# A hybrid decoder layer on eight cores: four warm-up matmuls, an alternating order of the first weights, wider latent matmuls, and expert row 0 gathered on the top keys

## The chip, the cores and the metric

The kernel runs on the 8 cores of one Trainium2 chip. A core has TensorE (PE, with its weight loader PEld), VectorE (DVE), ScalarE (ACT), GpSimd (POOL), SyncE (SP) and 16 DMA engines. The metric is the device time in microseconds of the slowest core. The cores don't talk to each other: each computes 64 of the 512 output positions, reads all weights itself and repeats what it needs of the keys.

## The reference

One layer for x of 512 x 1024 in float32, with 16 meta tokens in front.

```python
hn = rms_norm(h, norm1_g[l])
p = jnp.einsum('bld,df->blf', hn, w_in[l])          # c_q 256, c_kv 128, k_rope 32, three gates of 512
attn = mla_attention(c_q, c_kv, k_rope, ...)         # 8 heads, causal
conv = short_conv(b_gate, c_gate, u, conv_w[l], conv_b[l])
h = h + concat(rms_norm(attn), rms_norm(conv)) @ w_out[l]
h = h + peer_ffn(rms_norm(h, norm2_g[l]), ...)
y = rms_norm(h, final_g)

# peer_ffn, for every position and each of 8 heads
v1, i1 = lax.top_k(s1, 16); v2, i2 = lax.top_k(s2, 16)   # scores against two sets of 128 keys
best, flat = lax.top_k(v1[:, None] + v2[None, :], 16)
expert = i1[flat // 16] * 128 + i2[flat % 16]
out = sum(softmax(best) * gelu(u[expert] @ x) * v[expert])
```

The best sum of two sorted lists is always the sum of their first entries.

## The kernel before

**Front.** SP issues the loads in one fixed order: for each k of eight a piece of x and a piece of `w_first` (c_q, c_kv and k_rope columns together), then the convolution's weights `w_conv` in twelve pieces, `w_uq`, `w_uk`, `w_uv`, `w_out[1]`; after the query's matmuls (`q_done`) `w_out[0]`, keys and the search's first weights `wq[0]`; after the gates (`gates_done` 2) `wq[1..3]`. PE starts with WARM_UP matmuls on zeros (its line in the listing shows only `junk`), then runs eight k of the first weights. Each k has a narrow part (the 64 own positions against 256 query columns, output partitions 0 to 63 of a bank, and the last 64 positions against 160 columns, output partitions 64 to 127 of another) and a wide part (four tiles of 128 positions against 160 columns). k waits for `x_ready` (VectorE multiplies x by its gain) and for its weights.

**Attention.** Keys stay in their latent form of 128 columns. A pair of heads has its 2 x 64 queries side by side: 128 columns of `q_lat`, `pT` and `o_lat`. PE's order is written out by hand: scores and transposed probabilities of the four pairs between pieces of the gates' matmuls; then, for each pair i, c_nat times probabilities (four tiles of 128 keys and one of 16 meta rows) into `lat_bank(i)`, which is bank(3, 0) for even i and bank(0, 1) for odd. After the first of them `turn_gates(1)` transposes the second gates, on which VectorE finishes the convolution (`mixed`, `mixed_g`, `mix_ready`). ScalarE copies each result to `o_lat` (`lat_ready`). `out_conv` multiplies by w_out[1] and waits for `mix_ready`; the eight matmuls by w_uv wait for all of `o_lat`.

**Search and experts.** `search(p)` forms the queries of two heads (128 partitions: 2 heads x 64 positions), transposes them and scores both key sets. VectorE's `choose(p)` takes the eight best of each set, their 64 sums, the eight best of those, turns places into expert numbers (`look_up`), then does the next eight. Each number names a row of 8 KB (u and v together). POOL gathers with an indirect DMA 128 rows at a time, one for each partition: 64 gathers of 1 MB, in a ring of SLOTS = 14. A gather n waits for `chosen` at each eighth row and, from 14 on, until row n - 14 has been added (`v_added`). VectorE takes the dot product of each landed row (L1071), ScalarE the gelu and a diagonal matrix, PE adds the weighted v part into PSUM. Most matmuls are recorded under L339, the helper `mm`, and most activations under L649. A float32 matmul shows as two records.

Of the kernel before, what the change touches and what calls it, by code (L numbers as in the profile page):

```python
# [19 lines left out]
T = 512  # L20
META = 16
L = T + META
TOK = T // CORES
HALO = 2
# [20 lines left out]
PART_D = HALF_D // 2  # L45
WARM_UP = 2
FIRST = QL + KVL + ROPE
# [44 lines left out]
def build_program(nc):  # L92
# [19 lines left out]
    with ctx:  # L112
# [123 lines left out]
        def sem(name):  # L236
            return ctx.enter_context(nc.semaphore(name))
# [41 lines left out]
            sem("query_done"), sem("query_ready"), sem("query_turned"), sem("queryT_ready"), sem("keys_scored"), sem("scores_read"))  # L279
        chosen, gate_exp = sem("chosen"), sem("gate_exp")  # L280

# [52 lines left out]
        def _(pe):  # L334
# [3 lines left out]
            def mm(out, lhsT, rhs, start, stop):  # L338
                return nc.tensor.matmul(out, lhsT, rhs, start=start, stop=stop)  # L339
# [10 lines left out]
            for k in range(KD):  # L350
                pe.wait_ge(x_ready, k + 1)
                pe.wait_ge(wfirst_loaded[k], 16)
                last = mm(bank(1, 0)[0:TOK, 0:QL], x[:, k, HALO:OWN], w_first[:, k, 0:QL], k == 0, k == KD - 1)
                if k == KD - 1:
                    last.then_inc(cq_done, 1)
                mm(bank(2, 1)[MT:128, 0:KVL + ROPE], x[:, k, T:XPAD], w_first[:, k, QL:], k == 0, k == KD - 1)
                for t in range(KTILES - 1):
                    to = bank(0, t // 3)[:, (t % 3) * (KVL + ROPE):(t % 3 + 1) * (KVL + ROPE)]
                    last = mm(to, x[:, k, 128 * t:128 * (t + 1)], w_first[:, k, QL:], k == 0 and t % 3 == 0, k == KD - 1 and t >= 2)
            last.then_inc(kv_done, 1)  # L360
# [132 lines left out]

            for i in range(PAIRS):
                pe.wait_ge(pT_ready, i + 1)
                if i == 0:
                    pe.wait_ge(z_ready, 1)
                if i == 1:
                    pe.wait_ge(max_ready, 3)
                if i >= 2:  # L500
                    pe.wait_ge(lat_ready, i - 1)
                cols = slice(128 * i, 128 * (i + 1))
                for t in range(4):
                    mm(lat_bank(i)[:, 0:128], c_nat[:, t, :], pT[:, t, cols], t == 0, False)
                mm(lat_bank(i)[:, 0:128], c_nat[meta, 4, :], pT_meta[meta, cols], False, True).then_inc(lat_done, 1)
                if i == 0:
                    turn_gates(1)
# [21 lines left out]
            pe.wait_ge(wuv_loaded, 16)  # L529
            pe.wait_ge(lat_ready, PAIRS)  # L530
            for h in range(HEADS):
# [115 lines left out]
        def _(sc):  # L647
# [76 lines left out]
            copy_turned(3)  # L724
            for i in range(PAIRS):
                sc.wait_ge(lat_done, i + 1)
                act(o_lat[:, 128 * i:128 * (i + 1)], lat_bank(i)[:, 0:128], ACT.Copy, scale=small[:, V_GKV:V_GKV + 1]).then_inc(lat_ready, 1)
            for n in range(2):
# [68 lines left out]
        @block.gpsimd  # L797
        def _(pool):
            for n in range(ROWS):
                p, j = row_at(n)  # L800
                if j % PART == 0:
                    pool.wait_ge(chosen, n // PART + 1)
                if n >= SLOTS:
                    pool.wait_ge(v_added, n - SLOTS + 1)
                nc.gpsimd.indirect_dma_start(ring[:, n % SLOTS, :], None, experts_d,  # L805
                                             bass.IndirectOffsetOnAxis(ap=expert[:, p, j:j + 1], axis=0)).then_inc(row_loaded[n % SLOTS], 16)

        @block.vector
        def _(dve):
# [195 lines left out]

            def look_up(p, part, n, rank):

                ranks = iota[:, 0:n].unsqueeze(1).unsqueeze(1).broadcast_to([128, PART, 2, n])
                chain(V.tensor_tensor(hit[:, :, :, 0:n], rank.unsqueeze(3).broadcast_to([128, PART, 2, n]), ranks, ALU.is_equal))
                chain(V.tensor_tensor(hit[:, :, :, 0:n], hit[:, :, :, 0:n], topi_f[:, :, 0:n].unsqueeze(1).broadcast_to([128, PART, 2, n]), ALU.mult))  # L1010
                with nc.allow_low_precision(reason="whole numbers below NK * NK, of which all but two terms are zero"):
                    V.tensor_reduce(expert[:, p, part], hit[:, :, :, 0:n], AX.XY, ALU.add).then_inc(chosen, 1)

# [5 lines left out]
            def choose(p):  # L1019
# [7 lines left out]
                V.tensor_scalar(topi_f[:, 0, first], topi[:, 0, first], float(NK), None, ALU.mult)  # L1027
                chain(last)
                chain(V.tensor_copy(topi_f[:, 1, first], topi[:, 1, first]))
                chain(next8(cand[:, 0:PART * PART], best[:, p, first], flat[:, :]))  # L1030
                V.tensor_scalar(digit[:, 0], flat[:, :], 3, None, ALU.logical_shift_right)
                chain(V.tensor_scalar(digit[:, 1], flat[:, :], 7, None, ALU.bitwise_and))
                look_up(p, first, PART, digit[:, 0:2].rearrange("p s k -> p k s"))
                V.tensor_scalar(neg_best[:, p:p + 1], best[:, p, 0:1], -1.0, None, ALU.mult)
# [142 lines left out]
```

## Time and profile before

| | us |
|---|---|
| median of 3 runs | 306.44 |
| the runs | 306.86, 303.35, 306.44 |
| the profiled execution's own time | 303.24 |
| its span on the slowest core (core 6) | 301.4 |
| spans of the eight cores | 297.5 to 301.4 |
| busy: PE, DVE, ACT, POOL | 169.3, 152.9, 66.6, 60.9 |
| moved by DMA on a core | 92.42 MB, of which 67.11 MB by the gathers |

The profile is of one execution; times in it count from the span's start. The span leaves out 1.8 us of the execution's time. A busy share over the whole span is a mean of stages with different limits, so the stages are read by windows. The DMA share is the mean over 16 engines.

### The profile page before, as it was taken

The numbers are of one execution on the slowest core, as the hardware profiler recorded it, in microseconds if no ns is written. First come the engines' busy times: TensorE is split into PE (matmuls) and PEld (weight loads), VectorE is DVE, ScalarE is ACT, GpSimd is POOL, SyncE is SP. The second block draws the span as 40 slices with busy tenths as digits, with TensorE's granted clock in tenths as the row PEclk, the third lists the DMA queues.
The fourth block names the chain that finished last, engine by engine and source line by source line (L and its number), as shares of the span: only waits on it lengthen the run. The fifth ranks groups of instructions, "written<-read, shape, count | busy, mean of one in ns | idle before, by whom it ended". The sixth has DMA issues, their size and how long they took to land.

```text
span 301.4 us, 2981 instructions; the slowest of 8 cores (297.5 to 301.4 us)
## 1 busy us (share of the span) xinstructions
PE 169.3 (56%) x1008; PEld 83.0 (28%) x1008; DVE 152.9 (51%) x455; ACT 66.6 (22%) x176; POOL 60.9 (20%) x68
## 2 busy tenths in 40 slices
PE   6997999999891002960980660290091066019553
PEld 2773455475660001340360210120030021002211
DVE  2545266534397934344993895534434334343351
ACT  2335226611212202010223330200020030020124
POOL 0000000000057400630550261063044026102000
PEclk9999999999998555895796595588578559558795
DMA  7999999999859999999999999999999999999940
GB/s 128 283 298 295 314 320 333 333 334 337 304 149 256 321 344 335 336 336 336 337 328 341 339 334 339 334 323 335 341 341 336 345 322 326 347 333 331 342 165 35
DMA packets 15651, 92.42 MB, mean 307 GB/s; under 512 B 2066, under 2 KB 3474, under 8 KB 6676
## 3 DMA queue, kind: packets, MB, share of 16 engines
q0 software_dynamic: 9216, 67.11, 66.5%
q1 hardware_dynamic: 6420, 25.12, 26.5%
q8 instruction: 8, 0.13, 0.2%
q14 instruction: 7, 0.06, 0.0%
HBM read 91.96 MB, written 0.26 MB: 306 GB/s over the span
## 4 chain that ended last, share of the span: by engine, by line
DMA 56%; PE 25%; DVE 5%; SPq 5%; issue 3%; POOL 3%; ACT 2%; DVEq 0%; POOLq 0%
DMA ring<-experts,expert 51%; PE Q L339 22%; DMA w_conv<-w_conv 5%; DVE ring L1071 3%; POOL ring L805 3%; SPq L295 2%; SPq L294 2%; ACT w_diag L649 1%; ACT acts L649 1%; PE Q L476 1%; DVE weight L1079 1%; SPq L302 1%; PE Q L400 0%; SPq L297 0%; PE Q L554 0%
## 5 line engine op out<-in xcount | busy, mean ns | idle before, releaser
L339 PE MATMUL Q<-ring,w_diag 128*64 128x512 f32 x256 | 73.1, 730 | 119.2 <-ACT w_diag L649 119.2
L1071 DVE CUSTOM_DVE_ANT_0 ring<-ring,Q 128x1024 f32<-128x1024 f32 x64 | 77.3, 1220 | 89.0 <-DMA ring<-experts,expert 88.8
L805 POOL DMA_INDIRECT ring<-experts,expert x64 | 60.7, 948 | 213.4 <-PE Q L339 117.6
L339 PEld LDWEIGHTS Q<-ring,w_diag 128*64 128x64 f32 x256 | 23.4, 168 | 166.0 <-issue 166.0
L649 ACT ACTIVATE acts<-dots,ss 128x8 f32<-128x8 f32 (+3 forms) x11 | 3.3, 299 | 121.4 <-DVEq L1074 121.4
L649 ACT ACTIVATE w_diag<-small_t,weight 128x64 f32<-128x64 f32 x64 | 18.0, 339 | 18.7 <-PE Q L339 15.2
L339 PE MATMUL Q<-w_conv,x 128*32 128x512 f32 (+1 forms) x96 | 18.9, 603 | 1.7 <-DMA w_conv<-w_conv 1.6
L339 PE MATMUL Q<-w_first_t,x 128*128 128x160 f32 (+2 forms) x96 | 16.6, 353 | 1.5 <-DMA w_first_t<-w_first 1.5
L339 PE MATMUL Q<-wq,hT 128*64 128x128 f32 x256 | 17.0, 277 | 0.0
L339 PEld LDWEIGHTS Q<-wq,hT 128*64 128x64 f32 x256 | 13.9, 137 | 3.5 <-issue 2.5
L339 PEld LDWEIGHTS Q<-w_first_t,x 128*128 128x128 f32 (+1 forms) x96 | 11.6, 186 | 7.8 <-issue 6.7
L649 ACT ACT_TABLE_LOAD x10 | 12.8, 1283 | 0.9 <-PEq L1172 0.7
L835 DVE TENSOR_SCALAR x<-x,small_t 128x528 f32<-128x528 f32 x8 | 4.0, 495 | 11.0 <-ACT sq L649 11.0
L649 ACT ACTIVATE sq<-x 128x528 f32<-128x528 f32 x8 | 5.1, 642 | 13.3 <-DMA x<-x_cols 13.3
L649 ACT ACTIVATE q_sb<-Q,ss 128x128 f32<-128x128 f32 x8 | 2.9, 367 | 20.7 <-PE Q L339 20.7
L339 PEld LDWEIGHTS Q<-w_conv,x 128*32 128x32 f32 (+1 forms) x96 | 4.8, 118 | 9.4 <-DMA w_conv<-w_conv 4.8
L1071 DVE DVE_READ_ACCUMULATOR2_ANT dots<- 128x1 f32 x64 | 5.3, 82 | 0.0
L1003 DVE MAX8 topv<-Q 128x8 f32<-128x128 f32 x8 | 2.3, 291 | 4.9 <-PE Q L339 4.9
L339 PE MATMUL Q<-keys_t,qT 128*128 128x128 f32 x16 | 3.9, 326 | 1.5 <-ACT qT L649 1.5
L649 ACT ACTIVATE probs<-shifted,row_neg 128x528 f32<-128x528 f32 x4 | 2.9, 735 | 7.7 <-DVE row_neg L913 7.7
L1079 DVE SCALAR_TENSOR_TENSOR weight<-acts,gate_inv,gate 128x8 f32<-128x8 f32 (+3 forms) x11 | 2.5, 224 | 4.3 <-ACT acts L649 4.3
L339 PE MATMUL Q<-junk 128*128 128x512 f32 x4 | 3.8, 1101 | 1.5 <-DVE junk L823 1.5
(183 smaller groups left out, 173.9 us busy)
## 6 DMA issues: line engine op xcount, KB each, us to landing
wq<-w_query SPq DMA_DIRECT2D x4, 2048.0 KB, 25.7
w_conv<-w_conv SPq DMA_DIRECT2D x12, 512.0 KB, 17.2
x<-x_cols SPq DMA_DIRECT2D x8, 264.0 KB, 7.9
w_out_conv<-w_out SPq DMA_DIRECT2D x1, 2048.0 KB, 24.6
w_out_att<-w_out SPq DMA_DIRECT2D x1, 2048.0 KB, 26.5
w_first_t<-w_first SPq DMA_DIRECT2D x8, 208.0 KB, 7.7
ring<-experts,expert POOLq DMA_INDIRECT x64, 22.6
w_uq_t<-w_uq SPq DMA_DIRECT2D x1, 768.0 KB, 15.1
```

The source lines that it names most:

```text
L294: sp.dma_start(x[:, k, 0:L], x_d[:, k, :]).then_inc(x_loaded[k], 16)
L295: sp.dma_start(w_first[:, k, :], wfirst_d[:, k, :]).then_inc(wfirst_loaded[k], 16)
L302: sp.dma_start(w_conv[n][:, ks, :], wconv_d[n][:, ks, :]).then_inc(wconv_loaded[n][h], 16)
L339: return nc.tensor.matmul(out, lhsT, rhs, start=start, stop=stop)
L476: nc.tensor.transpose(bank(2, 0)[:, 128 * t:128 * (t + 1)], probs[:, i % 2, 128 * t:128 * (t + 1)], ident)
L649: return nc.scalar.activation(to, src, f, **kw)
L805: nc.gpsimd.indirect_dma_start(ring[:, n % SLOTS, :], None, experts_d, bass.IndirectOffsetOnAxis(ap=expert[:, p, j:j + 1], axis=0)).then_i ...
L835: V.tensor_scalar(x[:, k, 0:L], x[:, k, 0:L], vec(V_G1, k), None, ALU.mult).then_inc(x_ready, 1)
L1003: chain(V.max(vals, values))
L1071: V.tensor_tensor_reduce(out=ring[:, i % SLOTS, 0:D], in0=ring[:, i % SLOTS, 0:D], in1=Q[0][:, :], scale=1.0, scalar=0.0, op0=ALU.mult, op ...
L1079: V.scalar_tensor_tensor(weight[:, p, part], acts[:, p, part], gate_inv[:, p:p + 1], gate[:, p, part], ALU.mult, ALU.mult).then_inc(weight ...
```

## The change

- `WARM_UP` is 4, was 2.
- In each odd k of the first weights the narrow part comes first, in each even k the wide part: two narrow parts, then two wide parts follow each other.
- c_nat times probabilities is done for two pairs at once, 256 columns: two groups of five matmuls, not four, with two copies to `o_lat`. The first waits for the second pair's probabilities (`pT_ready` 2) and `z_ready`, the second for the fourth pair's and `max_ready` 3. `turn_gates(1)` still follows the first group. No wait on `lat_ready` is left between the groups, as each uses its own bank once.
- In `choose(0)` one instruction on VectorE writes expert number 0 from the first key of each set, before the sums are searched; POOL's gather 0 waits for that (`top_chosen`), gather 1 for `chosen`. `look_up` then leaves column 0 of that list alone.

```diff
-WARM_UP = 2
+WARM_UP = 4
@@ first weights
-                last = mm(bank(1, 0)[0:TOK, 0:QL], x[:, k, HALO:OWN], w_first[:, k, 0:QL], k == 0, k == KD - 1)
-                if k == KD - 1:
-                    last.then_inc(cq_done, 1)
-                mm(bank(2, 1)[MT:128, 0:KVL + ROPE], x[:, k, T:XPAD], w_first[:, k, QL:], k == 0, k == KD - 1)
-                for t in range(KTILES - 1):
-                    to = bank(0, t // 3)[:, (t % 3) * (KVL + ROPE):(t % 3 + 1) * (KVL + ROPE)]
-                    last = mm(to, x[:, k, 128 * t:128 * (t + 1)], w_first[:, k, QL:], k == 0 and t % 3 == 0, k == KD - 1 and t >= 2)
+                for narrow in (k % 2 == 1, k % 2 == 0):
+                    if narrow:
+                        last = mm(bank(1, 0)[0:TOK, 0:QL], x[:, k, HALO:OWN], w_first[:, k, 0:QL], k == 0, k == KD - 1)
+                        if k == KD - 1:
+                            last.then_inc(cq_done, 1)
+                        mm(bank(2, 1)[MT:128, 0:KVL + ROPE], x[:, k, T:XPAD], w_first[:, k, QL:], k == 0, k == KD - 1)
+                        continue
+                    for t in range(KTILES - 1):
+                        to = bank(0, t // 3)[:, (t % 3) * (KVL + ROPE):(t % 3 + 1) * (KVL + ROPE)]
+                        last = mm(to, x[:, k, 128 * t:128 * (t + 1)], w_first[:, k, QL:], k == 0 and t % 3 == 0, k == KD - 1 and t >= 2)
@@ c_nat times probabilities
-            for i in range(PAIRS):
-                pe.wait_ge(pT_ready, i + 1)
+            for i in range(PAIRS // 2):
+                pe.wait_ge(pT_ready, 2 * i + 2)
                 if i == 0:
                     pe.wait_ge(z_ready, 1)
-                if i == 1:
+                else:
                     pe.wait_ge(max_ready, 3)
-                if i >= 2:
-                    pe.wait_ge(lat_ready, i - 1)
-                cols = slice(128 * i, 128 * (i + 1))
+                cols = slice(256 * i, 256 * (i + 1))
                 for t in range(4):
-                    mm(lat_bank(i)[:, 0:128], c_nat[:, t, :], pT[:, t, cols], t == 0, False)
-                mm(lat_bank(i)[:, 0:128], c_nat[meta, 4, :], pT_meta[meta, cols], False, True).then_inc(lat_done, 1)
+                    mm(lat_bank(i)[:, 0:256], c_nat[:, t, :], pT[:, t, cols], t == 0, False)
+                mm(lat_bank(i)[:, 0:256], c_nat[meta, 4, :], pT_meta[meta, cols], False, True).then_inc(lat_done, 1)
...
-            pe.wait_ge(lat_ready, PAIRS)
+            pe.wait_ge(lat_ready, PAIRS // 2)
@@ ScalarE
-            for i in range(PAIRS):
+            for i in range(PAIRS // 2):
                 sc.wait_ge(lat_done, i + 1)
-                act(o_lat[:, 128 * i:128 * (i + 1)], lat_bank(i)[:, 0:128], ACT.Copy, scale=small[:, V_GKV:V_GKV + 1]).then_inc(lat_ready, 1)
+                act(o_lat[:, 256 * i:256 * (i + 1)], lat_bank(i)[:, 0:256], ACT.Copy, scale=small[:, V_GKV:V_GKV + 1]).then_inc(lat_ready, 1)
@@ POOL
-                if j % PART == 0:
+                if n == 0:
+                    pool.wait_ge(top_chosen, 1)
+                elif n == 1 or j % PART == 0:
                     pool.wait_ge(chosen, n // PART + 1)
@@ VectorE, look_up and choose
-                    V.tensor_reduce(expert[:, p, part], hit[:, :, :, 0:n], AX.XY, ALU.add).then_inc(chosen, 1)
+                    V.tensor_reduce(expert[:, p, part.start + known:part.stop], hit[:, known:, :, 0:n], AX.XY, ALU.add).then_inc(chosen, 1)
...
                 V.tensor_scalar(topi_f[:, 0, first], topi[:, 0, first], float(NK), None, ALU.mult)
                 chain(last)
+                if p == 0:
+                    with nc.allow_low_precision(reason="whole numbers below NK * NK"):
+                        V.scalar_tensor_tensor(expert[:, p, 0:1], topi[:, 0, 0:1], float(NK), topi[:, 1, 0:1], ALU.mult, ALU.add).then_inc(top_chosen, 1)
                 chain(V.tensor_copy(topi_f[:, 1, first], topi[:, 1, first]))
...
-                look_up(p, first, PART, digit[:, 0:2].rearrange("p s k -> p k s"))
+                look_up(p, first, PART, digit[:, 0:2].rearrange("p s k -> p k s"), 1 if p == 0 else 0)
```

## Rows read from the trace of the kernel before

**Rows 1.** The page, part 4: shares of the chain that ended last.
```profile
DMA 56%; PE 25%; DVE 5%; SPq 5%; issue 3%; POOL 3%; ACT 2%; DVEq 0%; POOLq 0%
```

**Rows 2.** Windows, core 6: stretch, busy us (instructions) by engine, clock, DMA share, GB/s.
```profile
66.00:81.00 15.00, 14.11 (x146) 8.44 (x142) 4.98 (x15) 3.12 (x11) 0.00 (x0) 1.00 0.98 333
81.00:87.00 6.00, 5.91 (x68) 4.05 (x70) 4.89 (x31) 0.64 (x2) 1.97 (x2) 1.00 0.27 108
87.00:96.00 9.00, 3.98 (x46) 2.77 (x42) 7.30 (x40) 2.97 (x7) 6.60 (x8) 0.96 0.96 248
96.00:292.00 196.00, 80.67 (x390) 31.77 (x392) 100.45 (x261) 30.85 (x92) 52.09 (x55) 0.70 0.98 332
```

**Rows 3.** Chain of waits, core 6: start, length, what. Dot products of rows 7 and 63.
```profile
116.19 1.22 DVE ring L1071
...
291.99 1.22 DVE ring L1071
```

**Rows 4.** Timeline of POOL, first gather of core 5, then of core 6.
```profile
83.15 1.07 POOL L805 DMA_INDIRECT ring<-experts,expert  x1 [82.70 <-DVE expert L1012]
...
84.72 1.07 POOL L805 DMA_INDIRECT ring<-experts,expert  x1 [84.28 <-DVE expert L1012]
```

**Rows 5.** Spans and mean granted TensorE clock of the cores.
```profile
core 5: 297.5 us, clock 0.794
core 6: 301.4 us, clock 0.788
```

**Rows 6.** Windows of one microsecond, core 5, columns as in rows 2.
```profile
87.00:88.00 1.00, 1.00 (x12) 0.71 (x14) 0.90 (x5) 0.28 (x1) 0.85 (x1) 1.00 1.04 434
```

**Rows 7.** Timeline, core 6, PE and PEld: start, length, instruction, [idle before <- releaser].
```profile
1.49 3.78 PE L339 MATMUL Q<-junk 128*128 128x512 f32 x4 [1.49 <-DVE junk L823]
...
19.53 0.20 PEld L339 LDWEIGHTS Q<-w_first_t,x 128*64 128x64 f32 x4 [0.17 <-issue]
...
21.39 0.20 PEld L339 LDWEIGHTS Q<-w_first_t,x 128*64 128x64 f32 x4 [0.17 <-DVE x L835]
...
40.08 0.19 PEld L339 LDWEIGHTS Q<-w_conv,x 128*64 128x64 f32 x2 [0.40 <-DMA w_conv<-w_conv]
```

**Rows 8.** Chain of waits, core 6, the wait in the front.
```profile
16.43 13.98 DMA w_conv<-w_conv
```

**Rows 9.** Timeline, core 6: fourth pair's scores, and the matmul that follows them.
```profile
50.90 1.16 PE L339 MATMUL Q<-cT,q_lat 128*128 128x264 f32 x4
...
52.22 2.78 PE L339 MATMUL Q<-w_conv,x 128*32 128x512 f32 x24
```

**Rows 10.** Timeline, core 6, around c_nat times probabilities.
```profile
59.33 1.16 PE L339 MATMUL Q<-pT,c_nat 128*128 128x128 f32 x8
...
60.42 0.48 PE L339 MATMUL Q<-pT_meta,c_nat 16*128 16x128 f32 x2
...
60.84 0.66 PE L400 MATMUL Q<-small_t,gates 128*128 128x128 f32 x4
...
63.29 0.42 DVE L964 TENSOR_TENSOR mixed_g<-mixed,small_t 128x256 f32<-128x256 f32 x1
...
65.74 1.94 PE L339 MATMUL Q<-w_out_conv,mixed_g 128*64 128x512 f32 x8
```

**Rows 11.** wq, core 6: first issue, first matmul, and landing times of all four.
```profile
38.71 0.35 SPq L324 DMA_DIRECT2D wq<-w_query  x1
...
74.09 1.09 PE L339 MATMUL Q<-wq,hT 128*64 128x128 f32 x16
...
DMA to landing us min/median/max: 17.3/25.7/31.1
```

**Rows 12.** Timeline of DVE, core 6, in the first choice of experts.
```profile
82.36 0.16 DVE L1027 TENSOR_SCALAR topi_f<-topi 128x8 f32<-128x8 uint32 x1
82.43 0.16 DVE L1029 CAST topi_f<-topi 128x8 f32<-128x8 uint32 x1
...
84.16 0.29 DVE L1012 TENSOR_REDUCE expert<-hit 128x8 uint32<-128x128 f32 x1
```

More of the change, by code:

```diff
@@ L279, in build_program @@
             sem("query_done"), sem("query_ready"), sem("query_turned"), sem("queryT_ready"), sem("keys_scored"), sem("scores_read"))
-        chosen, gate_exp = sem("chosen"), sem("gate_exp")
+        top_chosen, chosen, gate_exp = sem("top_chosen"), sem("chosen"), sem("gate_exp")
         u_dotted, part_dotted, gelu_ready, weight_ready, diag_ready, v_added = (
@@ L1004, in next8, with look_up @@
                 return V.max_index(idx, vals, values)
-            def look_up(p, part, n, rank):
+            def look_up(p, part, n, rank, known=0):
                 ranks = iota[:, 0:n].unsqueeze(1).unsqueeze(1).broadcast_to([128, PART, 2, n])
```

## Prediction

> **What bounds the kernel now.** I read the page's shares of the chain that ended last first: DMA holds 56% of it and PE 25% [rows 1]. Then the windows of the slowest core, because a share over 301 us mixes stages. They show three stretches. Up to 81 us the DMA engines are full (share 0.98, 333 GB/s) while PE is also nearly full (14.11 of 15 us). From 81 to 87 us the DMA share is 0.27 and 108 GB/s. From 87 to 96 us the share is back at 0.96 but brings only 248 GB/s, and from 96 us to the end it is 0.98 and 332 GB/s [rows 2]. In that last stretch PE works 81 of 196 us and VectorE 100, so neither sets the pace. The chain of waits gives the pace of the rows: the dot product of row 7 starts at 116.19 and that of row 63 at 291.99, so 175.80 / 56 = 3.14 us a row of 1 MB [rows 3]. Nothing the diff does to compute after 96 us could matter, and it does nothing there.
>
> So the time is: the moment at which the stream of 64 gathers starts, plus 64 rows at 3.14 us, plus a tail of 301.4 - 292.0 = 9.4 us that the diff leaves alone. What can be won is the hole between the last weights and the first rows. At the pace of the last stretch, 81:87 lacks 6 * (1 - 108 / 332) = 4.0 us of stream, and 87:96 lacks 9 * (1 - 248 / 332) = 2.3 us.
>
> That an earlier start is kept to the end can be read between cores. Core 5 issues its first gather at 83.15, core 6 at 84.72; their spans are 297.5 and 301.4. Over all eight cores the order is looser (the one that starts last does not end last), but the difference does not vanish on the way [rows 4, 5]. Core 5 also draws 434 GB/s for one microsecond right after its start, above the 332 of the long stretch [rows 6]. The engines can thus move more than they get later, and the pace of 3.14 us comes from something shared and not from one engine's work. The HBM Reference page of the Trainium skill (section Specifications) gives some 358 GB/s for each core of a pair that share an HBM domain. The 332 here lies under it; a sum by 358 would put a row at 2.9 us, and the measured 3.14 is used.
>
> **Four warm-up matmuls, and narrow first for odd k.** Two warm-ups are 4 records of 512 columns and 3.78 us with the last one's way through the array [rows 7]. By the later 0.22 us for 264 columns [rows 9] four would take 4 * 0.43 = 1.7, so they run at about half that pace, that of the lower of the clock's two levels. Two more add 1.7 to 3.4 us, and k = 0 can be pushed back by no more than that. The alternating order cuts the changes between a 64-column and a 128-column tile from 15 to 8 over the eight k. One k takes 21.39 - 19.53 = 1.86 us [rows 7]; the columns alone are 256 beside 160 in the narrow part and four times 160 in the wide one, 0.43 + 1.07 = 1.50 by the 0.22, so a change costs 0.18 and the largest gain is 7 * 0.18 = 1.3 us. But PE waits for x of k = 7 at 21.39 in any case, and what is gained before it is lost in that wait. A loss is caught too: the chain runs through a wait for w_conv from 16.43 to 30.41 [rows 8], and the weight loader waits again at 40.08 for the next piece [rows 7]. I cost both edits at 0. They would come to between -1.3 and +3.4 us were that cover gone. SP's loads of w_out_att and wq[0] wait for the query's matmuls, which stand behind the wait for w_conv themselves, so no transfer moves.
>
> **c_nat times probabilities, two pairs at once.** From the wait at 40.08 to the first search PE is the chain, so this counts. Before: 8 records at 59.33 give way to the meta rows at 60.42, which give way to the gate transposes at 60.84. A pair costs 1.09 + 0.41 = 1.50 us, four 6.0, and w_out_conv begins at 65.74 [rows 10]. A record takes 1.09 / 8 = 0.136 us. At 264 columns six records of the same weight width take 52.22 - 50.90 = 1.32, 0.22 each [rows 9], so 128 columns need only 0.107, and the rest is the weight load, which each record waits for. With 256 columns a record is thus some 0.215: 8 * 0.215 + 2 * 0.215 = 2.15 us for two pairs, 4.3 for four; with 0.1 more for each meta record 4.7. Below, PE is free for w_out_conv 1.3 to 1.7 us earlier. But the gate transposes now follow a group of 2.15 to 2.35 instead of 1.50, so they and VectorE's convolution tail come 0.65 to 0.85 later: mixed_g is written at 63.29 + 0.42 = 63.71 now, at 64.4 to 64.6 then, and out_conv waits for it (mix_ready). PE goes on at 64.45 to 64.6 in place of 65.74. I take **1.2 us**. The bounds are 0 (a 256-column record at twice 0.136) and 1.3. ScalarE's two copies of 256 columns need some 0.1 us more than those of 128; two out_conv blocks (1.3 us) lie over the last one. The second group starts at some 61.9 and waits for the fourth pair's probabilities; ScalarE copies those behind the transposes that precede 59.33, while the first group runs. Next in line is wq[0]: the longest landing of wq is 31.1 us after its issue; SP issues wq[0] at 38.7, so it is in by 69.8, against a first query matmul at 74.09 - 1.2 = 72.9 [rows 11]. That cover is 3 us.
>
> **Row 0 gathered on the top keys.** Before, the first gather starts at 84.72, 0.27 us after the reduction that writes `expert` (84.16 to 84.45). Now a single scalar_tensor_tensor goes in between the two conversions at 82.36 and 82.43. It starts at 82.43, takes some 0.17, and gives 82.60 + 0.27 = 82.87 for POOL, 1.85 us earlier [rows 4, 12]. It needs no wait of its own. It delays what stands behind it on VectorE by one step, 82.43 - 82.36 = 0.07 us, and the reduction over seven columns instead of eight gives back less than that. POOL is done with row 0 at 82.87 + 1.07 = 83.94, before row 1's list is ready at 84.52; row 1 goes where row 0 went, 84.8. Nothing else waits on POOL's queue and the row's slot is empty. So the stream starts 1.85 us earlier with a row whose 1 MB needs 3.14 us at the late pace: it has enough bytes to bridge the 1.9 us until row 1. I take **1.85 us**. The bounds: 0, if the bytes of row 0 get their time from the tail of wq[3], and 3.14 - 0.07 = 3.07, if row 0 is entirely through before row 1 starts, so that row 1 stands where row 0 stood.
>
> **The sum.** 1.2 + 1.85 - 0 = 3.05 us off the profiled run of 303.24 (span 301.4 and 1.8 around it), so 300.2 there. The median of the three runs shown is 306.44, with one at 303.35 beside it; the profiled run lies 3.2 below the median. I put the forecast on the median: 306.44 - 3.05 = **303.4 us**. Both levels are in the range.
>
> **Rivals.**
> - *The last engine's tail decides.* The hole is a mean over 16 engines: at a share of 0.27 over 81:87 some carry wq[3] on while others are idle. If the stream can go no faster than the engine that finishes its weights last, row 0's pieces on it only queue, and so does the gain of PE: 306.4 to 305.2, I write 305.6. The page DMA: Bandwidth & Descriptors of the Trainium skill (Queues, rings and completion order) says that an engine takes turns between its queues packet by packet, which is how this would come about. For it: that share. Against it: the 434 GB/s of core 5, by which an engine that is behind can catch up. Chance 0.18.
> - *Row 0 fits wholly into the hole.* 3.07 + 1.2 = 4.3 us: 302.1. For it: 4.0 us of stream are missing in 81:87. Against it: by the sum only 1.9 us lie between the two issues. Chance 0.15.
> - *PE gains nothing.* If the wide records cost twice the narrow, or the wait for mixed_g takes all of the 1.2, only 1.85 remain: 304.6. Against: the 264-column rows. Chance 0.12.
> - *Slower: the pace of the gathers.* One mechanism, in 96:292: eight cores that now start closer to the weights' tail and to each other share the memory differently, and a row takes longer. With 63 rows, 3.05 / 63 = 0.048 us more a row, 3.14 to 3.19, takes all of the gain; at 3.21 the time is 307.8. For it: the runs of one kernel already lie 3.5 us apart, and only this stretch is long enough to hide that. Against: the diff touches nothing there. Chance 0.10.
>
> **How the numbers follow.** The forecast has 0.45, its own range 302.4 to 304.4 on the level of the median. The range over the cases goes from 299.2 (the second rival on the level of the profiled run, 298.9, all but reached) to 306.3 (PE and row 0 near their lower bounds on the median's level). About 2 in 10 lie outside, most of it in the last rival and in the tail rival at its end. Some 2% is what a measurement of this kernel tells from no change, 6.1 us here: no case gives that by itself, and only a run on the lower level against the median gets there. Faster 0.10, within 2% 0.87, slower 0.03.
>
> **What would show it.** In the new profile: w_out_conv 1.2 us earlier against the wide group, with a short wait for VectorE in front of it; wide records near 0.215; the first gather 1.85 + 1.2 us earlier (about 81.7 on the slowest core) and the second at about 83.6; the chain's wait for w_conv at the same place whatever the warm-up does; the dot product of row 7 some 3 us earlier (113.1) and the same 3.14 us a row after it. The prediction is wrong if the second gather's time has moved but row 7 has not (the tail rival), if row 7 has moved by over 4 us, if the pace leaves 3.11 to 3.17, or if k = 0 comes so late that the chain no longer runs through w_conv.

## The result, and the profile after

The changed kernel takes 302.51 us (median of 13 runs) beside 304.15 us for the kernel before on the same chip, also 13 runs: a ratio of **0.9942 [0.9923, 0.9961]**, 0.6% less. A second comparison gave 0.9926 [0.9887, 0.9965] (e11 below). That is within 2%, as forecast. But the forecast was 3.05 us off 306.44, 1.0%, and what came is 0.6% (0.4 to 0.8%), about 1.8 us. The level 303.4 was met in part by luck, because the comparison's runs of before lie 2.3 us under the median that was shown. (The ratios here and below leave out executions in which one die ran slower at a lower clock, so they can differ a little from the quotient of two medians.)

The profiled execution took 301.89 us. Cores 0 to 3 sit on one die of the chip, cores 4 to 7 on the other. Spans and granted clock of its cores, from the view of the cores:

```profile
core 0: 299.0 us, clock 0.760
core 1: 300.1 us, clock 0.757
core 2: 296.6 us, clock 0.752
core 3: 299.5 us, clock 0.762
core 4: 294.8 us, clock 0.795
core 5: 297.3 us, clock 0.776
core 6: 295.5 us, clock 0.760
core 7: 297.8 us, clock 0.764
```

Core 6, which was the slowest [rows 5], lost 5.9 us. The slowest is now core 1, and cores 0 to 3 are together slower than cores 4 to 7. The page is that of core 1; its chain and its GB/s in 40 slices of 7.5 us:

```profile
GB/s 140 291 290 290 316 330 322 323 347 339 304 302 307 325 341 339 345 193 278 322 331 340 339 325 342 341 325 325 346 331 344 330 335 321 344 342 339 327 214 35
...
DMA 41%; PE 27%; DVE 10%; another core or an unknown queue 10%; SPq 5%; ACT 4%; issue 3%; POOL 0%; DVEq 0%; POOLq 0%
```

A tenth of this chain is "another core or an unknown queue", time in which the trace names no instruction as the one waited for. [Rows 1] have no such part, but they are of core 6, and the change did not bring it: in the trace of before the chain of core 1 has 14% of it and 35% DMA, and after the change the chain of core 6 still has none and 56% DMA. The hole at 81 us (slices 11 and 12) is nearly closed, but a hole stands at slices 18 and 19, from 127.5 to 142.5 us: 193 and 278 GB/s (283 and 296 on core 1 before).

First what went as foreseen, on core 6. The windows, columns as in [rows 2]:

```profile
81.00:87.00 6.00, 6.00 (x79) 4.09 (x73) 5.44 (x36) 0.96 (x2) 3.90 (x4) 1.00 0.77 273
87.00:96.00 9.00, 2.80 (x24) 1.72 (x22) 7.36 (x43) 2.60 (x6) 6.63 (x8) 0.76 0.97 269
96.00:292.00 196.00, 93.47 (x398) 36.16 (x398) 101.17 (x256) 33.56 (x98) 49.95 (x53) 0.66 0.96 325
```

81:87 carries 273 GB/s, not 108. (The last window is lower than before only because core 6 is done with its gathers at 287.) The chain of core 6, beside [rows 3] and [rows 8]:

```profile
15.71 15.00 DMA w_conv<-w_conv
...
111.90 1.22 DVE ring L1077
...
286.99 1.22 DVE ring L1077
```

Row 7's dot product is 4.3 us earlier, 111.90 for 116.19, and 175.09 / 56 = 3.13 us a row follow. POOL's first two gathers there, beside [rows 4], issued at 81.60 and 83.50:

```profile
81.60 1.08 POOL L808 DMA_INDIRECT ring<-experts,expert  x1 [81.15 <-DVE expert L1034]
83.50 0.94 POOL L808 DMA_INDIRECT ring<-experts,expert  x1 [0.82 <-DVE expert L1015]
```

Over all eight cores the first gather moved from a mean of 84.29 to 81.22, 3.07 us; 3.05 was forecast. The second is at 83.12. Its list is what before gave the first gather, so work ahead of the list brought 84.29 - 83.12 = 1.17 us, and row 0's own shortcut 83.12 - 81.22 = 1.90.

The wide group on core 6, PE and one row of VectorE, beside [rows 10]:

```profile
58.90 1.99 PE L339 MATMUL Q<-pT,c_nat 128*128 128x256 f32 x8
60.82 0.69 PE L339 MATMUL Q<-pT_meta,c_nat 16*128 16x256 f32 x2
61.44 0.66 PE L403 MATMUL Q<-small_t,gates 128*128 128x128 f32 x4
61.94 1.89 PE L339 MATMUL Q<-pT,c_nat 128*128 128x256 f32 x8
63.76 0.69 PE L339 MATMUL Q<-pT_meta,c_nat 16*128 16x256 f32 x2
64.47 1.94 PE L339 MATMUL Q<-w_out_conv,mixed_g 128*64 128x512 f32 x8
...
63.90 0.42 DVE L967 TENSOR_TENSOR mixed_g<-mixed,small_t 128x256 f32<-128x256 f32 x1
```

From the group's start to w_out_conv it is 64.47 - 58.90 = 5.57 us, where it was 6.41: 0.84 less. Over the eight cores the mean is 5.58 for 6.41, and in every later run of either form it is 5.57 to 5.58 or 6.40 to 6.41. So this edit is worth **0.83 us**, not 1.2. mixed_g is written at 64.32, just ahead of the 64.47: PE hardly waits for it. A wide record takes 1.92 / 8 = 0.24 us and a wide meta record 0.31.

The front: four warm-ups last 5.26 us and the first weights' matmul starts at 7.18.

```profile
1.49 5.26 PE L339 MATMUL Q<-junk 128*128 128x512 f32 x8 [1.49 <-DVE junk L826]
7.18 1.90 PE L339 MATMUL Q<-w_first_t,x 128*128 128x160 f32 x12 [0.43 <-DMA w_first_t<-w_first]
```

Over the cores that matmul starts 0.5 us later than before (7.53 for 7.02), and on core 6 the chain's wait for w_conv still ends at 30.71 (30.41 before).

Now cores 0 to 3, where semaphore increments of TensorE reach ScalarE late. In the rows `remote` stands where the trace names no instruction that ended the wait. ScalarE on core 1 (two rows), then on core 6 (one), at the second search's first query; then the pieces of core 1 on VectorE: the first eight best of the second choice, the first dot product; then POOL's gather of row 14:

```profile
94.85 0.37 ACT L650 ACTIVATE q_sb<-Q,ss 128x128 f32<-128x128 f32 x1 [10.47 <-remote]
102.27 0.28 ACT L650 ACTIVATE qT<-Q 128x128 f32<-128x128 f32 x1 [7.05 <-remote]
...
86.22 0.37 ACT L650 ACTIVATE q_sb<-Q,ss 128x128 f32<-128x128 f32 x1 [1.31 <-PE Q L339]
```

```profile
103.43 0.30 DVE L1006 MAX8 topv<-Q 128x8 f32<-128x128 f32 x1 [14.87 <-PE Q L339]
...
115.97 1.22 DVE L1077 CUSTOM_DVE_ANT_0 ring<-ring,Q 128x1024 f32<-128x1024 f32 x1
...
128.62 0.93 POOL L808 DMA_INDIRECT ring<-experts,expert  x1 [30.05 <-PE Q L339]
```

On core 1 the query's activation waits 10.47 us and the one after it 7.05, on core 6 1.31. PE's matmuls that carry the two increments are recorded at 85.38 and 95.32, and the increments arrive at 94.83 and 102.24. So the second choice gets its first scores at 103.4, and VectorE, which does `choose(1)` ahead of all dot products, starts row 0's at 115.97, though row 7 has landed at 111.04. The eight dot products follow back to back, the GELU, the weights, PE's sum, and only then is a slot free and row 14 issued: 128.62. The last bytes of row 13 land at 129.22, so the ring of 14 has run all but dry. Windows of core 1:

```profile
120.00:126.00 6.00, 0.00 (x0) 0.00 (x0) 5.57 (x12) 0.42 (x2) 0.00 (x0) 0.50 0.98 337
126.00:132.00 6.00, 5.63 (x16) 1.93 (x18) 6.00 (x11) 2.12 (x8) 1.93 (x3) 0.60 0.53 173
...
142.00:290.00 148.00, 75.63 (x301) 27.76 (x299) 76.03 (x200) 25.29 (x76) 39.52 (x42) 0.68 0.99 333
```

126:132 lacks 6 * (1 - 173 / 333) = 2.9 us of stream. The same wait was in the trace of before, on core 3, the second slowest by 0.1 us:

```profile
95.21 0.37 ACT L649 ACTIVATE q_sb<-Q,ss 128x128 f32<-128x128 f32 x1 [8.81 <-remote]
...
131.75 0.93 POOL L805 DMA_INDIRECT ring<-experts,expert  x1 [29.97 <-PE Q L339]
```

There row 13 lands at 133.51, so the ring still had 1.8 us in hand. The change brings rows 0 to 13 about 3 us earlier, but the late increment does not move as far (the first dot product of cores 0 to 3 starts at a mean of 117.24 before and 115.58 after, 1.7 us), and the margin shrinks.

### The profile page after: what moved, and what is told of

It reads as the page before. It is cut to its first block, busy times and chain, and to the rows that moved or that the text cites. A ratio compares the mean times of both kernels' runs of the same rounds, so it can differ in the third digit from the quotient of the medians.

```text
span 300.1 us, 2946 instructions; the slowest of 8 cores (294.8 to 300.1 us)
## 1 busy us (share of the span) xinstructions
PE 179.6 (60%) x992; PEld 86.9 (29%) x992; DVE 152.0 (51%) x456; ACT 66.1 (22%) x174; POOL 60.6 (20%) x68
## 4 chain that ended last, share of the span: by engine, by line
DMA 41%; PE 27%; DVE 10%; another core or an unknown queue 10%; SPq 5%; ACT 4%; issue 3%; POOL 0%; DVEq 0%; POOLq 0%
DMA ring<-experts,expert 37%; PE Q L339 24%; DVE ring L1077 5%; DMA w_conv<-w_conv 4%; SPq L294 2%; SPq L295 2%; ACT w_diag L650 1%; SPq L302 1%; PE Q L479 1%; ACT acts L650 1%; PE Q L586 1%; DVE weight L1085 1%; ACT q_sb L650 1%; PE Q L403 0%
## 5 line engine op out<-in xcount | busy, mean ns | idle before, releaser
L339 PE MATMUL Q<-ring,w_diag 128*64 128x512 f32 x256 | 79.0, 780 | 91.8 <-ACT w_diag L650 91.7
L1077 DVE CUSTOM_DVE_ANT_0 ring<-ring,Q 128x1024 f32<-128x1024 f32 x64 | 76.5, 1219 | 71.2 <-DMA ring<-experts,expert 71.0
L339 PEld LDWEIGHTS Q<-ring,w_diag 128*64 128x64 f32 x256 | 24.5, 175 | 143.5 <-issue 143.5
L650 ACT ACTIVATE w_diag<-small_t,weight 128x64 f32<-128x64 f32 x64 | 18.1, 340 | 19.6 <-PE Q L339 16.2
L339 PE MATMUL Q<-wq,hT 128*64 128x128 f32 x256 | 20.4, 303 | 1.4 <-issue 1.4
L339 PEld LDWEIGHTS Q<-wq,hT 128*64 128x64 f32 x256 | 16.2, 151 | 6.1 <-issue 5.2
L339 PE MATMUL Q<-w_first_t,x 128*128 128x160 f32 (+2 forms) x96 | 14.6, 325 | 1.2 <-DVE x L838 0.6
L586 PE MATMUL Q<-small_t,q_sb 128*128 128x128 f32 x8 | 3.0, 380 | 11.9 <-issue 8.8
L339 PE MATMUL Q<-keys_t,qT 128*128 128x128 f32 x16 | 5.0, 406 | 7.2 <-ACT qT L650 7.2
L339 PE MATMUL Q<-junk 128*128 128x512 f32 x8 | 6.5, 988 | 1.5 <-DVE junk L826 1.5
L339 PEld LDWEIGHTS Q<-keys_t,qT 128*128 128x128 f32 x16 | 3.1, 244 | 9.2 <-ACT qT L650 8.8
```

Of the source, the lines that this page charges most:

```text
L586: nc.tensor.transpose(bank(3, 0)[:, 128 * side:128 * (side + 1)], q_sb[:, side, :], ident).then_inc(query_turned, 1)
L650: return nc.scalar.activation(to, src, f, **kw)
L1077: V.tensor_tensor_reduce(out=ring[:, i % SLOTS, 0:D], in0=ring[:, i % SLOTS, 0:D], in1=Q[0][:, :], scale=1.0, scalar=0.0, op0=ALU.mult, op ...
```

## The experiments

Twelve runs in three groups, each group on one chip. The theory: the change wins 3.05 us at the first gather, and a second hole, behind `choose(1)` on the die where TensorE's increments come late, gives part of it back. Rivals: the parts are not worth what the sum says; the gathers' pace suffers from shared memory.

**The parts alone.** e1: the kernel before with only the wide groups. e2 and again e9: only row 0's gather on the top keys. e3: only the four warm-ups and the alternating order. The diffs are those parts of the change.

> Only c_nat times probabilities for two pairs at once. Theory (second hole): PE comes free for w_out_conv about 1.1 us earlier than before and the first gather starts 1.1 us earlier on every core; on cores 4 to 7 that is kept to the last row, on cores 0 to 3 it is mostly lost, as their second choice of experts ends near 115 us whatever happens before it, so the ring of 14 rows is processed no earlier. Slowest core 0.2 to 0.8 us faster, ratio 0.998. Rival (pace): all cores keep 1.1 us, unless a row takes longer than 3.14 us on all of them alike. Ratio 0.996 or no change.

> Only row 0 gathered on the top keys. First gather 1.85 us earlier, second at its place plus 0.07. Theory (second hole): cores 4 to 7 end 1 to 2 us earlier, cores 0 to 3 by less than 1, since their rows 0 to 7 wait for the late choice. Ratio 0.996 to 0.998. Rival (tail of the weights): row 7 lands no earlier on any core, ratio 1.000.

> Only the four warm-up matmuls and the alternating order of the first weights. All theories: the chain still runs through the wait for w_conv, the first gather moves by less than 0.3 us, ratio 1.000 within 0.002. If the ratio is under 0.998 the step that costed these edits at nothing was wrong.

e1: **0.9966 [0.9942, 0.9991]**, the first gather at a mean of 81.72, where e3, which has neither the wide groups nor the early row, has 82.98 on the same chip: 1.26 us, of which 0.83 in the groups themselves. Its time fits the rival of the expectation (0.996, all cores keep the gain) better than the theory (0.998, the die with the late increments keeps little): that die gained 1.2 us and the other 0.4 (table below). e3: **1.001 [0.997, 1.005]**: the front is worth nothing, as priced. e2 gave no ratio (301.81 us in 6 runs, beside 301.41), though its first gather is at 81.10, 1.88 before e3's. It was timed once more:

> Row 0's early gather alone, without the warm-up, the narrow matmuls and the wide groups, timed again since the first comparison gave no ratio. By the term of the sum alone: 1.85 us, 0.6%, so 0.994. By the second hole on one die, which gave back about half of the whole change's saving there: about 1.0 us, 0.9965. If the early row is worth nothing: 1.000.

e9: **0.9948 [0.9919, 0.9977]**. The full 0.994 and the half (0.9965) both lie in the interval; no effect does not. So neither single part, timed alone, shows that the second hole gives anything back.

**Without the front, and the change again.** e10 is the changed kernel without its two edits at the front, e11 the changed kernel itself, on the chip of e9.

> The changed kernel without its two edits at the front (two warm-up matmuls again, every k of the first weights wide). The prediction costs these edits at nothing: the same time as the changed kernel, 0.994 of before. If they carried part of the gain, this one is nearer to 1 than the changed kernel beside it; if they cost something (their run alone gave 1.001 [0.997, 1.005]), it is faster by up to 0.3%.

> The changed kernel, unaltered, on the same chip as the others of this group, as their common measure: 0.994 of before. Profile: first gather issued at a mean of about 81.2 us or a little less, a stall of 7 to 16 us of the second search's query activation on the four cores of one die, and there a pace of 3.16 to 3.21 us a row from row 7 to row 63 against 3.13 on the other die.

e10: **0.9912 [0.9885, 0.9940]**; e11: **0.9926 [0.9887, 0.9965]**. The front carries no part of the gain; a cost of it up to 0.3% isn't excluded. The stall is on cores 0 to 3 once more, 6.3 to 10.5 us at the first activation. The pace part of e11's expectation was wrong: from the landing of row 7 to that of row 63 it is 3.16 to 3.20 us a row on those cores, but 3.15 to 3.19 on the others too.

**Dot products first.** e4 and again e12: the changed kernel with the first eight rows served before the second choice; e5: the same order in the kernel before.

```diff
@@ ScalarE
             gate_of(0)
-            gate_of(1)
             for n in range(len(GROUPS)):
-                if n in (2, 3):
+                if n in (1, 2, 3):
                     gate_of(n)
@@ VectorE
             choose(0)
-            choose(1)
             invert_gate(0)
-            invert_gate(1)
             dve.wait_ge(x2_done, 1)
             for n in range(len(GROUPS)):
                 dot_rows(n)
-                if n in (3, 4):
+                if n in (2, 3, 4):
                     invert_gate(n - 1)
                 weigh(n)
-                if n in (1, 2):
+                if n in (0, 1, 2):
                     choose(n + 1)
```

> The changed kernel, with the dot products, gelu and weights of rows 0 to 7 ahead of the second choice of experts on VectorE (ScalarE's second gate follows its third query). Nothing is left out. Theory (second hole): on cores 0 to 3 the dot product of row 7 no longer starts near 124 but as the row lands, near 112; row 14 is issued near 115 instead of 128, the dip of the DMA share there goes away, and these cores end 2 to 3 us earlier; cores 4 to 7 hardly move. Slowest core 1.5 to 3 us faster than the changed kernel, ratio to the kernel before near 0.987. Rival (pace of the shared memory): cores 0 to 3 keep their time within 0.5 us, ratio 0.994 as the changed kernel.

> The kernel before, with only the order on VectorE changed: the dot products, GELU and weights of rows 0 to 7 stand ahead of the expert choice of the second half of the tokens. With the run that has the change and this order (0.9858 [0.9825, 0.9891] of before) and the change alone (0.9942 [0.9923, 0.9961]) it makes a square of four. Theory (the change saves about 3.05 us at its first gather, and on cores 0 to 3 the wait of rows 0 to 7 behind the second choice gives half of it back): once that wait is gone in both, the change is worth its whole 3.05 us, 1.0%, so this kernel is at 0.9858 + 0.0101 = 0.996 of before, about 300.2 us beside 301.4. Rival (the loss has another place, later in the row loop, and the new order is worth the same with and without the change): 0.9858 / 0.9942 = 0.9916, about 298.9 us. Profile: row 0's gather is issued where it is before (within 0.5 us); GELU of rows 0 to 7 ends about 8 us earlier than before on cores 0 to 3; pace of rows 7 to 63 is 3.10 to 3.13 us.

> The changed kernel with the dot products, GELU and weights of rows 0 to 7 ahead of the second choice, again, beside the changed kernel on the same chip. Second-hole theory: 0.986 of before, 0.8% below the changed kernel beside it, a pace of 3.10 to 3.13 us on all cores though the stall of the query activation stays. If the first measurement owed its size to that chip, it is above 0.990 here.

(What the text of e5 calls the second half of the tokens is the second pair of heads, `choose(1)`.)

e4: **0.9858 [0.9825, 0.9891]**, 296.92 us beside 301.41. e12, on another chip: **0.9862 [0.9816, 0.9909]**, 301.52 beside 305.64, and 301.52 / 303.62 = 0.9931 of e11. e5: **0.9955 [0.9924, 0.9987]**. The theory had said 0.996, the rival 0.9916, just outside the interval. The pace of e12 is 3.14 to 3.17 and so is that of e5, not 3.10 to 3.13: that part was wrong in both. In e4 row 14 goes out at a mean of 119.0 on cores 0 to 3, not near 115. Core 1 of e4: ScalarE, VectorE's wait ahead of its first dot product and that product, POOL's row 14, and the window in which the changed kernel has its hole:

```profile
94.32 0.37 ACT L650 ACTIVATE q_sb<-Q,ss 128x128 f32<-128x128 f32 x1 [10.32 <-remote]
...
106.89 0.16 DVE L1069 RECIPROCAL gate_inv<-gate_sum 128x1 f32<-128x1 f32 x1 [18.73 <-ACT gate L650]
107.08 1.22 DVE L1076 CUSTOM_DVE_ANT_0 ring<-ring,Q 128x1024 f32<-128x1024 f32 x1
...
119.73 0.93 POOL L807 DMA_INDIRECT ring<-experts,expert  x1 [21.56 <-PE Q L339]
```

```profile
126.00:132.00 6.00, 4.25 (x50) 2.96 (x47) 6.00 (x12) 0.00 (x0) 3.71 (x4) 1.00 1.01 348
```

The stall is as long as ever (10.32), but the second choice no longer stands between it and the dot products: row 14 goes out 8.9 us earlier and the window has 348 GB/s for 173. The late increments have not left the path, though. VectorE still idles 18.73 us ahead of the first dot product, for ScalarE's `gate`, which stands in ScalarE's queue behind `take_query(1)`, the two waits of 10.32 and 7.02 us. On core 5, without the stall, the same wait is 2.67 us. This is why row 14 misses 115, and no run here puts `gate_of(0)` ahead of `take_query(1)`.

**The ring's margin.** Take as the margin the time from row 14's issue to row 13's landing: when it is near zero, the DMA engines have little left to do. Means of the four cores of the die with the stall, one profile each, with the DMA rate of 124 to 138 us:

| kernel | row 14 issued | margin, us | GB/s |
|---|---|---|---|
| before | 129.9 | 3.1 | 329 |
| e6, before again | 130.3 | 4.1 | 315 |
| e3, front alone | 129.2 | 2.3 | 315 |
| e1, wide alone | 127.1 | 2.4 | 308 |
| changed | 128.2 | 1.7 | 278 |
| e11, changed again | 128.3 | 3.1 | 295 |
| e2, row 0 alone | 128.6 | 0.8 | 270 |
| e9, row 0 alone again | 129.4 | 2.0 | 295 |
| e10, without the front | 128.8 | 2.3 | 286 |
| e5, before, dots first | 121.6 | 11.8 | 332 |
| e4, changed, dots first | 119.0 | 9.6 | 340 |
| e12, the same again | 120.5 | 11.0 | 332 |

On the other die the margin is 13.3 to 14.3 us (means again) and the rate 327 to 342 GB/s in all twelve. Against 332 GB/s, 14 us at 278 lack 14 * (1 - 278 / 332) = 2.3 us, at 295 1.6; before lacks 0.1 and 0.7. The five profiles with row 0 early and the old order lack 1.6 to 2.6 us, the four without it 0.1 to 1.0. Among the small margins the order is loose (3.1 us goes with 329 and with 295 GB/s); what the table shows is the step to margins of 9.6 us and more.

**What the stall hangs on.** e6 is the kernel before once more, for a profile on the chip of e7 and e8. e7 is the changed kernel with one more wait of POOL ahead of row 0, `pool.wait_ge(keys_scored, 4)`; e8 has it ahead of row 1 instead.

> The kernel before once more, unchanged, for a profile on the chip on which the next two run. On cores 0 to 3 the first query activation of the second search waits about 8 to 16 us for TensorE's increment and the second choice ends above 110 us; on cores 4 to 7 it waits about 1.3 us and the choice ends at about 97 us. First gathers issued at a mean of about 83.0 us if it is the chip of the earlier runs, 84.3 if it is that of the first profile. If the stall is an accident of one chip or one execution, it is gone here or sits on other cores.

> The changed kernel, with row 0's gather held until the second search has scored all its keys, so that no row gather is in flight during that search. Theory 1 (gathers in flight delay TensorE's increments on cores 0 to 3): the 8 to 16 us waits of the second search's query activations are gone on all cores, the second choice ends at about 97 us everywhere, and row 0 is issued at about 91 us: row 63 lands 7 to 10 us later than with the change on cores 4 to 7. Theory 2 (the stall has nothing to do with gathers): the waits stay, row 0 is issued at about 103 us on cores 0 to 3 and at about 91 us on cores 4 to 7, and the span is 20 us or more longer than with the change. Its time is not to be compared with before as a version.

> The changed kernel, with row 1's gather (not row 0's) held until the second search has scored all its keys. Theory 1a (the stream of gathers, not one of them, delays the increments on cores 0 to 3): the waits are below 3 us on all cores. Theory 1b (one gather in flight is enough): the first wait of 8 to 16 us stays, on cores 0 to 3 alone. Theory 2 (nothing to do with gathers): as in the run that holds row 0. On cores 4 to 7 row 1 is issued at about 90 us and row 63 lands about 4 to 6 us later than with the change.

e6, ScalarE on core 5, then on core 1:

```profile
93.27 0.37 ACT L649 ACTIVATE q_sb<-Q,ss 128x128 f32<-128x128 f32 x1 [8.04 <-remote]
...
85.64 0.37 ACT L649 ACTIVATE q_sb<-Q,ss 128x128 f32<-128x128 f32 x1 [1.31 <-PE Q L339]
```

On this chip the stall is on cores 4 to 7, and it was there in e5 too. It belongs to a die, not to a core number. The same activation on core 1 of e7, then on core 5 of e8:

```profile
87.66 0.37 ACT L650 ACTIVATE q_sb<-Q,ss 128x128 f32<-128x128 f32 x1 [1.67 <-PE Q L339]
```

```profile
86.52 0.37 ACT L650 ACTIVATE q_sb<-Q,ss 128x128 f32<-128x128 f32 x1 [1.31 <-PE Q L339]
```

The longest of these first waits is 1.68 us over all cores of e7 and 1.31 in e8. The stall is gone with the gathers held, and also with row 0 alone in flight. Holding costs more than the stall: e7 ran 310.60 us (row 0 issued at 91.2, row 63 landed 8.3 us later than in e6 on the die that has no stall there; expected were 7 to 10 later than with the change), e8 306.91 (row 1 at 91.0; row 63 3.7 us later), one execution each, beside 305.19. So the run of gathers that POOL issues from row 1 on brings the stall about. The same two profiles have it back in the third search, where gathers flow again: there the first wait is 10.0 to 11.0 us on cores 4 to 7 and 6.6 to 8.8 on cores 0 to 3. Whether it is their traffic or POOL's work in issuing them isn't told apart by a run. Issuing alone is hardly all of it: on core 1 of the changed kernel POOL's fourteenth issue ends at 98.57, and the second late increment still comes at 102.24. Why one die of each chip has it stays open.

**The two dies in the timed executions.** One profile a kernel is thin, so here are the mean spans of four cores over the timed executions that the comparisons use, as differences to before on the same chip, in us, with twice the standard error:

| kernel | die with the stall | other die |
|---|---|---|
| e3, front | +0.1 +- 0.8 | +0.1 +- 0.5 |
| e1, wide | -1.2 +- 0.5 | -0.4 +- 0.5 |
| e2, row 0 (two executions only) | -0.1 +- 0.6 | -1.0 +- 0.6 |
| e9, row 0 again | -1.5 +- 0.7 | -1.4 +- 0.6 |
| e10, without the front | -2.0 +- 0.5 | -1.8 +- 0.6 |
| e11, changed | -1.7 +- 0.5 | -1.9 +- 0.4 |
| e5, before, dots first | -1.4 +- 0.6 | -0.1 +- 0.8 |
| e4, changed, dots first | -4.4 +- 0.8 | -1.9 +- 0.6 |
| e12, the same again | -3.7 +- 0.7 | -2.2 +- 0.4 |

In before the die with the stall is 1.6 to 1.8 us slower than the other on all three chips, and it sets the time. With the dot products first it loses this lag (e12: 0.3 us left), while the other die gains nothing by the order. On the die with the stall the change is worth 1.7 us in the old order, and in the new one 3.7 - 1.4 = 2.3 or 4.4 - 1.4 = 3.0. By that the hole would eat 0.6 to 1.3 us; each of these has an error of about 1 us, so the sign rests on the table of margins rather than on this difference, and the size isn't shown. On the other die the change is worth about 1.9 us in either order.

## Why the prediction was right or wrong

- **Four warm-ups, alternating order: 0.** Right: e3 at 1.001, e10 no slower than e11. The two added warm-ups cost 5.26 - 3.78 = 1.48 us, just under the 1.7 to 3.4 of the working. The cover was not where the working had it first: the wait for x of k = 7 [rows 7] is 0.17 us, as long as its neighbours that end by issue. On core 6 the first weights end 0.5 us earlier (22.66 for 23.16), and that is lost in the wait for w_conv.
- **Row 0 on the top keys: 1.85.** At the issue it is exact: from the first matmul of wq to the first gather it is 84.29 - 73.65 = 10.64 us before and 81.22 - 72.44 = 8.78 after, 1.86 less. The shortcut's instruction and the two POOL starts are where the working put them.
- **c_nat times probabilities: 1.2.** The mechanism was right, the size off: 0.83, in all kernels that have it. I took 0.215 us for a record of 256 columns from the scores at 264 [rows 9]; it is 0.24, and the meta record 0.31. Twenty records at these prices come to 16 * 0.24 + 4 * 0.31 = 5.1 us, not 4.7. The wait for mixed_g that I had as a limit did not bind. Why the record costs 0.02 us more than a score's of 264 columns wasn't tried. At the first gather the error is hidden: 1.17 us came from ahead of the list, 0.83 of it here and the rest from a wide group that starts 0.38 us earlier (58.51 for 58.89), which the single-part runs do not give to any edit.
- **The sum: 3.05.** By the measured terms it is 1.86 + 0.83 = 2.69. The timed executions kept some 1.8 of it.
- **"Nothing the diff does to compute after 96 us could matter", and the same pace after row 7.** This step failed, as a mechanism; the time stayed in the range all the same. I had read it from shares over 196 us, in which PE is busy 81 and VectorE 100 [rows 2]: neither sets the pace on average. But there is one place, the first eight rows, where VectorE holds the ring shut behind `choose(1)`, and on one die its inputs come up to 10 us late. On cores 0 to 3 of the profile row 7 lands 2.9 us earlier and row 63 0.3; on cores 4 to 7 it is 2.7 and 2.6. Counted between landings, the pace left the 3.11 to 3.17 that I had named: 3.16 to 3.21 on cores 0 to 3 (the page's core at 3.21) and 3.13 on the others. (Counted between dot products, as in the prediction, cores 0 to 3 have 2.96 to 2.99, since the dot product of row 7 itself is late.) Of the 2.6 us that cores 0 to 3 lose between rows 7 and 63, 1.8 lie between rows 7 and 15 (27.1 us for 25.3), where the first slots come free. I had taken the chain of core 6 and the windows of cores 5 and 6, all on the die without the stall. Core 3, with a span of 301.3, would have shown it. This profile overstates what the step cost: in the timed executions the die with the stall keeps 1.7 us of the change in e11 and the other die 1.9, each with an error of some 0.5.
- **The rivals.** *The last engine's tail*: it asked for a second gather that moves and a row 7 that doesn't; row 7 moved 2.8 us of 3.07. There is a trace of it in row 0 itself, which lands only 2.0 us earlier. The page DMA: Bandwidth & Descriptors of the Trainium skill (Queues, rings and completion order) has an engine take turns between its queues; the trace agrees in so far as row 0's landing moves less than its issue while wq[3] still lands (at 84.9 on core 6, where row 0 is issued at 81.60), and the rows behind it lose nothing by it. *Row 0 wholly in the hole* (4.3 us): no. *PE gains nothing*: no, 0.83. *The pace*: in the profile a slower row was right in sign on cores 0 to 3; but most of it lies at the ring that runs dry, between rows 7 and 15, and the dots-first order removes it and leaves the memory as it was. A small loss of pace over all rows on both dies is not excluded.
- **What is not explained.** On the die without the stall 1.9 us of 2.69 are kept in the timed executions, while its margin is 12 us or more on every core of every profile. The other 0.8 us, with an error of 0.4, have no place in the traces: there the pace lies between 3.10 and 3.19 us a row over the profiles, and 0.05 us a row is 2.8 us over 56 rows, more than what is sought. The die with the stall lacks 1.0 us of the 2.69 as well, so the hole need not be what holds the gain down even there. Two cores of a pair share memory by the HBM Reference page of the Trainium skill (Specifications), which puts a core's share at some 358 GB/s; the 325 to 348 GB/s of the long windows shown here lie under that (the 434 of one microsecond [rows 6] above it), and no run here tells whether the early start costs a neighbour something.

The fastest version is e4/e12, the change with the dot products first: 0.9858 and 0.9862 of before, 0.7% under the changed kernel.

## What to carry to other kernels

An earlier start of a stream through a ring can lose part of its microseconds if the first slots don't come free earlier too: compute, for each core, the time from the first reissue to the landing of the last row in the ring, and price what fixes the one and not the other. Read this on cores of both dies before a gain in the front is carried to the end, since the slowest core of one profile need not show the wait that limits most executions. Where an engine's queue puts a computation for later rows (here the second choice, some 10 us of VectorE) ahead of serving rows that have landed, turn them round: here that was worth more (2.0 us on the die with the stall, e12 against e11) than the whole change. Then look at what the served rows still wait for: in e4 it is one activation that stands in ScalarE's queue behind the late input.

## What the runs showed that was not expected

- While POOL issues gathers back to back, in the second search TensorE's increments to ScalarE come some 4 to 15 us late on the four cores of one die (first waits of 5.6 to 16.2 us), and on time (1.3 us) on the other; so in every profile but e7 and e8, on cores 0 to 3 in ten of them and on cores 4 to 7 in the two of the chip of e5 and e6. The same PE work with the gathers held has no such wait.
- It returns at the later searches: the chain of core 1 after the change has 10.46 us of "another core or an unknown queue" from 130.12 on, and e4 11.29 us from 121.23. There the other die waits too, 6.6 to 9.0 us in the third search where the die with the stall waits 9.8 to 11.1, so only a part of these waits belongs to the die. With 14 rows in flight and the next choice not yet due, e4 ends early all the same.
- On cores 0 to 3 of the changed kernel PE is granted 0.50 (1.2 GHz) in 96 to 126 us, after it has stood idle behind the late increments, and on core 1 0.60 in the window 126:132 in which it resumes; core 1 of e4 has 1.00 (2.4 GHz) in that window, its PE having resumed at 117.48.
